# Mixer projections of a hybrid decoder trunk: five nearly equal blocks of columns in place of four of 512 and one of 16

## The diff under test

A second table of blocks, 416, 416, 416, 416 and 400 columns, is used by every mixer projection that runs through all five blocks. The samples are the last 16 columns of the last block. Engines that take blocks out of PSUM use the same table. In the pooling stage ScalarE now takes samples and the last 15 prompt rows out of the last block, ahead of its copy to the long buffer. The samples' columns are copied there too. Attention, its output projection and `out_blocks` keep the old table. In odd layers a block may now need two blocks of the normed input.

```diff
+MBLK = [(0, 416), (416, 416), (832, 416), (1248, 416), (1664, 400)]
...
-            def proj(w, col0, nk, src, t, name, blks=range(5), fresh=None):
+            def proj(w, col0, nk, src, t, name, blks=range(5), fresh=None, table=BLK):
 
                 n, wv = w
                 for bi in blks:
-                    t0, m = BLK[bi]
+                    t0, m = table[bi]
                     b = acc(t, *name, bi)
                     GRP[name, bi] = b
                     for kc in range(nk):
                         if fresh is not None:
-                            pe.wait_ge(*DV.at("h", fresh, bi, kc))
+                            for hb in range(t0 // 512, (t0 + m - 1) // 512 + 1):
+                                pe.wait_ge(*DV.at("h", fresh, hb, kc))
                         ins = pe.matmul(PSA[:, b, 0:m], lhsT=wv[:, kc, col0:col0 + 128], rhs=src[:, kc, t0:t0 + m],
                                         start=(kc == 0), stop=(kc == nk - 1))
                     ins.then_inc(*MM.inc(*name, bi))
...
-                        proj(w, jj * 128, 8, YA, DV, ("x", *name, pr * 2 + jj))
+                        proj(w, jj * 128, 8, YA, DV, ("x", *name, pr * 2 + jj), table=MBLK)
...
-                        for bi, (t0, n) in enumerate(BLK):
+                        for bi, (t0, n) in enumerate(MBLK):
                             b = GRP[("xa", j, cc), bi]
                             act.wait_ge(*MM.at("xa", j, cc, bi))
                             if bi == 4:
                                 if j and cc == 0:
+                                    act.wait_ge(*STO.at("xal", 0))
                                     act.wait_ge(*STO.at("xas", 0))
-                                act.activation(out=XAS[:, cc, :], in_=PSA[:, b, 0:n],
-                                               func=AF.Copy).then_inc(*AC.inc("xa", j, cc, bi))
-                                continue
-                            if bi == 3:
-                                if j and cc == 0:
-                                    act.wait_ge(*STO.at("xal", 0))
-                                act.activation(out=XAL[:, cc, :], in_=PSA[:, b, 497:512],
+                                act.activation(out=XAS[:, cc, :], in_=PSA[:, b, 384:400],
+                                               func=AF.Copy).then_inc(*AC.inc("xas", j, cc))
+                                act.activation(out=XAL[:, cc, :], in_=PSA[:, b, 369:384],
                                                func=AF.Copy).then_inc(*AC.inc("xal", j, cc))
                             act.activation(out=T0[:, 16 + t0:16 + t0 + n], in_=PSA[:, b, 0:n],
                                            func=AF.Copy).then_inc(*AC.inc("xa", j, cc, bi))
```

More of the change, by code:

```diff
@@ L402, in even_layer @@
                     for jj in range(2):
-                        proj(wg, jj * 128, 8, H, AC, ("gb", j, pr * 2 + jj))
+                        proj(wg, jj * 128, 8, H, AC, ("gb", j, pr * 2 + jj), table=MBLK)
                     wu = wcols(wab, 0, 8, 2 * D + pr * 256, 256)
                     for jj in range(2):
-                        proj(wu, jj * 128, 8, H, DV, ("u", j, pr * 2 + jj))
+                        proj(wu, jj * 128, 8, H, DV, ("u", j, pr * 2 + jj), table=MBLK)
                     memory_kv(i, pr)
@@ L411, in even_layer @@
                     for jj in range(2):
-                        proj(wx, jj * 128, 8, H, AC, ("xa", j, g * 2 + jj))
+                        proj(wx, jj * 128, 8, H, AC, ("xa", j, g * 2 + jj), table=MBLK)
                     wga = wcols(wab, 0, 8, D + g * 256, 256)
                     for jj in range(2):
-                        proj(wga, jj * 128, 8, H, AC, ("ga", j, g * 2 + jj))
+                        proj(wga, jj * 128, 8, H, AC, ("ga", j, g * 2 + jj), table=MBLK)
                     pm = weights(pmaps_d[j, g].rearrange("(kc p) d -> p kc d", p=128))
@@ L418, in even_layer @@
                     for jj in range(2):
-                        proj(pm, jj * 128, 2, TB, DV, ("ya", j, g * 2 + jj))
+                        proj(pm, jj * 128, 2, TB, DV, ("ya", j, g * 2 + jj), table=MBLK)
                 out_blocks(w_out_ab_d[j], 0, (i, 1), 2 * i + 1)
@@ L431, in odd_layer @@
                                 wcg = wcols(wc, 0, 8, 2 * D + c0, 256)
-                                proj(wcg, 0, 8, H, AC, ("cg", j, 0), [0], 2 * i)
+                                proj(wcg, 0, 8, H, AC, ("cg", j, 0), [0], 2 * i, MBLK)
                                 sums(2 * i, 3)
-                                proj(wcg, 0, 8, H, AC, ("cg", j, 0), [1], 2 * i)
+                                proj(wcg, 0, 8, H, AC, ("cg", j, 0), [1], 2 * i, MBLK)
                                 sums(2 * i, 4)
-                                proj(wcg, 0, 8, H, AC, ("cg", j, 0), [2], 2 * i)
+                                proj(wcg, 0, 8, H, AC, ("cg", j, 0), [2], 2 * i, MBLK)
                                 wxc = wcols(wc, 0, 8, 4 * D + c0, 256)
-                                proj(wxc, 0, 8, H, DV, ("xc", j, 0), range(3))
-                                proj(wcg, 0, 8, H, AC, ("cg", j, 0), [3, 4], 2 * i)
-                                proj(wxc, 0, 8, H, DV, ("xc", j, 0), [3, 4])
+                                proj(wxc, 0, 8, H, DV, ("xc", j, 0), range(3), table=MBLK)
+                                proj(wcg, 0, 8, H, AC, ("cg", j, 0), [3, 4], 2 * i, MBLK)
+                                proj(wxc, 0, 8, H, DV, ("xc", j, 0), [3, 4], table=MBLK)
                             else:
                                 wcg = wcg if jj else wcols(wc, 0, 8, 2 * D + c0, 256)
-                                proj(wcg, jj * 128, 8, H, AC, ("cg", j, fc))
+                                proj(wcg, jj * 128, 8, H, AC, ("cg", j, fc), table=MBLK)
                                 wxc = wxc if jj else wcols(wc, 0, 8, 4 * D + c0, 256)
-                                proj(wxc, jj * 128, 8, H, DV, ("xc", j, fc))
+                                proj(wxc, jj * 128, 8, H, DV, ("xc", j, fc), table=MBLK)
                             wbg = wbg if jj else wcols(wc, 0, 8, c0, 256)
-                            proj(wbg, jj * 128, 8, H, DV, ("bg", j, fc))
+                            proj(wbg, jj * 128, 8, H, DV, ("bg", j, fc), table=MBLK)
                             wgg = wgg if jj else wcols(wc, 0, 8, 6 * D + c0, 256)
-                            proj(wgg, jj * 128, 8, H, AC, ("gg", j, fc))
+                            proj(wgg, jj * 128, 8, H, AC, ("gg", j, fc), table=MBLK)
                         if half == 0:
```

## What the kernel has to compute

```python
def pool_sgu_mixer(h, ...):                       # even layers
    z = h @ w_in                                  # 1024 -> 5 * 1024: xa, ga, u, v, gb
    pooled = causal_multi_pool(ext, L, pos0)      # window mean minus the token, ext = context rows, xa
    ya = einsum('blgc,gcd->blgd', pooled, pool_maps) * pool_scale
    ya = ya * silu(ga)
    yb = u * chunk_spatial_mix(rms_norm(v), sgu_w, sgu_b) * silu(gb)
    return concatenate([ya, yb]) @ w_out, ext[:, -15:], vn

def short_conv_mixer(h, ...):                     # odd layers
    z = h @ w_in                                  # 1024 -> 4 * 2048: bg, cg, xc, g
    ext = concatenate([conv_buf, cg * xc])
    y = conv_w[0] * ext[:, 0:L] + conv_w[1] * ext[:, 1:L + 1] + conv_w[2] * ext[:, 2:L + 2]
    return (bg * y * silu(g)) @ w_out, ext[:, -2:]

for i in range(4):
    x = x + mixer_i(rms_norm(x)); x = x + cross_attend(rms_norm(x), k, v, w_q, w_o)
```

## The kernel as it stood

| | |
|---|---|
| time, median of 3 runs | 2972.88 us |
| the profiled execution | 2972.42 us, its span 2970.9 us on the slowest core |
| spans of the eight cores | 2957.1 to 2970.9 us |
| granted clock of TensorE, mean of a core | 0.978 to 0.991 |
| TensorE (PE) busy | 2787.0 us, 94%, 18544 matmuls |
| weight loads (PEld) busy | 1445.7 us, 49% |
| VectorE (DVE) busy | 1488.4 us, 50% |
| ScalarE (ACT) busy | 924.7 us, 31% |
| GpSimd (POOL) busy | 253.1 us, 9% |

### Profiler output for the unedited kernel

The page is one execution under the profiler, slowest core; times in us unless marked ns, Lnnn a source line. Parts: engine busy times, 40 slices in busy tenths (PEclk is TensorE's granted clock), DMA queues, the critical chain, the costliest instruction groups (busy, mean ns, idle before and its releaser), DMA issues.

```text
span 2970.9 us, 50142 instructions; the slowest of 8 cores (2957.1 to 2970.9 us)
## 1 busy us (share of the span) xinstructions
PE 2787.0 (94%) x18544; PEld 1445.7 (49%) x18544; DVE 1488.4 (50%) x2570; ACT 924.7 (31%) x1998; POOL 253.1 (9%) x348
## 2 busy tenths in 40 slices
PE   0699998999999999999989999989999999999997
PEld 0465443455454444445556554445544544444553
DVE  0543457546644444554654334664664443545556
ACT  1322022354322112235533112235532211223453
POOL 1001000010010000001100110001000100000010
PEclk7799999999999999999999999999999999999999
DMA  9026422485454423246752552247745541434485
GB/s 212 21 37 93 59 35 38 64 135 98 66 71 59 64 31 42 29 73 94 122 108 34 79 73 33 40 65 110 118 63 64 73 64 23 49 36 74 62 129 153
DMA packets 256027, 214.80 MB, mean 72 GB/s; under 512 B 10064, under 2 KB 229840, under 8 KB 255600
## 3 DMA queue, kind: packets, MB, share of 16 engines
q0 software_dynamic: 228608, 173.04, 42.7%
q1 hardware_dynamic: 27184, 38.55, 4.6%
HBM read 367.05 MB, written 19.62 MB: 130 GB/s over the span
## 4 chain that ended last, share of the span: by engine, by line
PE 89%; DVE 5%; SPq 2%; issue 1%; ACT 1%; DMA 1%; DVEq 0%; ACTq 0%
PE PSA L255 74%; PE PSA L362 4%; DVE TT L998 2%; PE PSA L270 2%; PE PSA L475 2%; PE PSA L497 2%; SPq L1238 1%; PE PSA L486 1%; DVE H L854 1%; PE PSA L331 1%; PE PSA L509 1%; PE PSA L340 1%; PE PSA L523 1%; DMA TT<-spoolt 1%; DVE TB L1010 1%
## 5 line engine op out<-in xcount | busy, mean ns | idle before, releaser
L255 PE MATMUL PSA<-H,WB 128*128 128x512 bf16 (+1 forms) x8704 | 1611.8, 343 | 9.8 <-ACT TT L728 3.7
L255 PEld LDWEIGHTS PSA<-H,WB 128*128 128x128 bf16 x8704 | 740.9, 97 | 843.1 <-issue 19.6
L255 PE MATMUL PSA<-YA,WB 128*128 128x512 bf16 (+1 forms) x3328 | 689.4, 363 | 14.9 <-DVE YA L1026 4.9
L255 PEld LDWEIGHTS PSA<-YA,WB 128*128 128x128 bf16 x3328 | 300.5, 97 | 356.6 <-issue 16.9
L630 ACT ACTIVATE H<-XP 128x512 bf16<-128x512 f32 (+1 forms) x296 | 179.0, 616 | 334.1 <-DVE XP L861 333.2
L861 DVE TENSOR_TENSOR XP<-PSA,XP 128x512 f32<-128x512 f32 x256 | 176.0, 689 | 191.6 <-PE PSA L255 190.7
L1045 DVE TENSOR_TENSOR TT<-PSA,TT 128x512 f32<-128x512 f32 (+1 forms) x160 | 90.7, 586 | 318.2 <-PE PSA L255 316.5
L854 DVE SCALAR_TENSOR_TENSOR H<-XP,GV,RS 128x512 bf16<-128x512 f32 x256 | 177.3, 744 | 44.8 <-ACT RS L625 40.8
L762 ACT ACTIVATE YA<-PSA 128x512 bf16<-128x512 f32 (+1 forms) x160 | 78.6, 513 | 282.8 <-PE PSA L255 282.8
L749 ACT ACTIVATE TT<-PSA 128x512 f32<-128x512 f32 (+1 forms) x160 | 78.4, 513 | 269.9 <-PE PSA L255 256.9
L885 DVE TENSOR_TENSOR XP<-PSA,XP 128x512 f32<-128x512 f32 (+1 forms) x160 | 91.1, 586 | 138.0 <-PE PSA L255 138.0
(11 more groups left out here) (128 smaller groups left out, 2010.0 us busy)
## 6 DMA issues: line engine op xcount, KB each, us to landing
TT<-ckt POOLq DMA_DIRECT2D x64, 512.0 KB, 11.5
TT<-cv POOLq DMA_DIRECT2D x64, 512.0 KB, 11.8
WB<-w_in_c POOLq DMA_DIRECT2D x64, 512.0 KB, 6.5
WB<-w_in_ab POOLq DMA_DIRECT2D x40, 512.0 KB, 10.2
XP<-xt SPq DMA_DIRECT2D x4, 2048.0 KB, 34.3
WB<-w_k POOLq DMA_DIRECT2D x16, 512.0 KB, 7.2
WB<-w_v POOLq DMA_DIRECT2D x16, 512.0 KB, 9.6
WB<-w_out_ab POOLq DMA_DIRECT2D x16, 512.0 KB, 5.4
```

Source lines behind the costliest of these rows:

```text
L255: ins = pe.matmul(PSA[:, b, 0:m], lhsT=wv[:, kc, col0:col0 + 128], rhs=src[:, kc, t0:t0 + m], start=(kc == 0), stop=(kc == nk - 1))
```

## Forecast, written ahead of the run

The prediction took TensorE to bound the kernel: 29 us gained over 228 groups, less 2 to 3 us lost again in the pooling stages, gave 2946 us, with a range of 2935 to 2959 us.

## Measured

The edit saved 0.78% of the run time.

The changed kernel takes 2948.74 us (median of six runs; five of them lie between 2946.13 and 2950.83). Against the kernel before on the same chip the ratio is 0.9922, with an interval of 0.99 to 0.9945: 16 to 30 us, some 23 us, are gained. The profiled execution took 2948.59 us, its span is 2947.1 us on the slowest core.

What follows compares the result with a forecast made beforehand.

Steps and rivals of the forecast that it cites:

- What bounds the kernel: Whole kernel: TensorE bounds it, busy 94% of the span, matmuls 89% of the chain; 98 ns weight loads fit under matmuls.
- The size of a group: Five-block projection group: 7.11 us before, 6.98 us after, from a fixed 2.6 ns a matmul and otherwise time by columns.
- The sum of 29 us for 228 groups: Projection groups, early output projections and short two-row groups: 228 x 0.126 = 29 us gained.
- What is lost again: Pooling stages: ScalarE's three copies delay VectorE's sums about 0.8 us, and TensorE waits longer; 2 to 3 us lost.
- The rival on the slower side: Pooled channels: equal blocks hold PSUM banks longer, 2 us at each of 16, 32 us, about 2976 us; no separate chance.
- The total: Whole kernel: 2946 us, a gain of 0.9%, range 2935 to 2959 us; chance of staying within 2% 0.95.

## Afterwards

### Why the prediction was right in the size of a group and short in what is lost

**Main cause of the outcome.** The kernel is bound by TensorE, and the block of 16 columns that the change removes was almost free: its eight matmuls took 7.11 - 4 x 1.727 = 0.20 us of a group's 7.11 us, 25 ns each. Spread over other blocks, its columns still cost 6.7 ns in each of eight matmuls, and the fifth block still costs the fixed 2.6 ns of a matmul: 8 x 9.3 ns = 0.07 us. What is saved is the floor under a very short matmul, 0.13 us a group: four groups went from 28.44 to 27.92 us. The proof is a kernel with blocks of 512, 512, 512, 448 and 80 columns: its four groups take 27.92 us as well, and it takes 2942.58 us, 0.9913 of before, where the change takes 2948.74 us, 0.9922. So the saving has nothing to do with blocks of equal length. Of a saving of 28.1 us in the stretches with new blocks the change kept 17.9; the other 5 us of its gain are mostly scatter elsewhere.

The Trainium skill, "TensorE: Matmul & The Clock Gate", section "Wait — 56ns, not 53.3ns?", states about 2.5 ns over the columns at 2.4 GHz and a floor of about 25 ns from start to start. The trace agrees: 216 ns at 512 columns, 176 at 416, 25 at 16.

**What bounds the kernel: right.** TensorE holds 89% of the chain before and after, and weight loads of 98 ns stay hidden under matmuls of 176 ns.

**The size of a group: right.** Forecast from the rows of before were 6.98 us a group; 27.92 / 4 = 6.98 us was measured. The sum of 29 us for 228 groups was right where TensorE alone sets the pace: the early output projections gained 1.03 us each (1.01 forecast), the second halves of the odd layers 3.5 and 3.9 us (3.7 by 0.126 us a group).

**What is lost again: wrong.** This is the step that failed. The forecast put 2 to 3 us on losses, all of them in the pooling stages, and nothing on the odd layers. Lost were 10.2 us of 28.1, four times as much.

- Heads of the odd layers, 5.6 us, not forecast at all, and the largest part. TensorE runs ahead there until all PSUM banks are full, while VectorE finishes the norm; a bank with 416 columns in it covers less time than one with 512, and the stall grew from 0.5 to 2.1 us. Blocks that straddle two blocks of the input also need two waits ahead of each matmul, which cost 1.2 us a layer: with one wait in place of two the stretch from layer 1's first gate copy to its first residual add fell from 234.1 to 232.9 us. With the first two groups of each odd layer back in old blocks the kernel took 2944.54 us in one run, and that stretch fell to 231.6 us.
- Pooling stages, 3.9 us. At equal clock a stage gained 0.4 to 0.8 us of the 1.9 that its groups save, so the waits cost some 2.5 us in both stages together. That is the size that was forecast. The stage's last groups run at the pace of VectorE's sums and ScalarE's copies: from the sums of the last pooled group to its small matmuls it is 28.13 us, and 28.05 before. The rest is the clock. A fall of the granted clock behind a wait some 90 us into the stage costs 1.2 to 1.5 us; it came in 8 of 16 passes (eight cores, two stages) before and in 14 of 16 after. The medians show none of this: 142.99 us before, 142.90 after.
- Gates of the even layers, 0.8 us. The traces point to the clock here too. The one core that ran the whole stretch of layer 0 at full clock took 125.71 us, the two such cores before 127.69: 2.0 us gained, all that 16 groups save. All other cores began the stretch at a lower clock, in layer 0 0.84 to 0.90 in its first 6 us before and 0.76 to 0.85 after.

**The rival on the slower side: the mechanism was real, in another place.** Banks that run out were priced at 32 us for the 16 pooled channels. In the pooling stages TensorE's wait for a bank grew by 3.9 us in all, 7.6 us against 3.7. What cost time is the same thing at the heads of the odd layers, where the stall grew by 1.6 us each.

**The total: near, and in part by luck.** Forecast were 2946 us and a gain of 27; measured were 2948.74 us and a gain of 23, inside the range. But the stretches that the change touches gained 17.9 us. The start of the kernel and the way from layer 1 to layer 2, in which the change has 0.6 us to gain, were 5.1 us shorter in this execution, 512.7 us against 517.8; in four other kernels that share them they took 513.5 to 517.3 us, so most of this share is scatter. The kernel before scatters by as much: 2971.16 and 2972.88 us in its first runs, 2965.79 to 2970.6 in five of seven runs beside the experiments.

### What to carry to other kernels

Before a short last block is merged into its neighbours, measure what it costs on the bound engine: here eight matmuls of 16 columns were 0.20 us of 7.11, and only 0.13 us of that could be won; a last block of 80 columns won all of it and kept the longer blocks. When blocks are resized, ask what each bank of PSUM covers in time: with a fixed number of banks, shorter blocks shorten TensorE's lead over the engines that empty them, and where these start late (after a norm, after a long sum) the stall grows. Count a gain only in stretches that the engine bounds; in the pooling stage less than half of the saving arrived. And before the median of a stretch is compared, look whether its cores ran at the same clock: here two kinds of cores, some 1.3 us apart, made a gain look like nothing.

### What the runs showed of the hardware that was not expected

- Waits that are already satisfied are not free once there are two ahead of each matmul: sixteen matmuls of 416 and 400 columns took 3.91 us with two waits each, and with one wait seventeen took 2.89 us, 0.244 against 0.170 us a matmul, at a granted clock of 1.00.
- Behind a stall of some 2 us the clock fell on some cores and not on others. In the kernel with one wait per matmul, five of eight cores ran the 3.4 us after a stall of 2.1 us in layer 3 at a granted clock of 0.50, which is 1.2 GHz (ten matmuls in place of twenty) and took 234.5 us for the stretch where the others took 232.8; the stall of 2.1 us in layer 1 of that kernel had no such effect on any core. In the pooling stages, behind a wait of 2.2 to 2.3 us, the clock fell in 8 of 16 passes of the kernel before and in 14 of 16 of the changed one, at 1.2 to 1.5 us each. The Trainium skill, "TensorE: Matmul & The Clock Gate", section "HAM oscillation — how this bites in real kernels", tells of waits after which TensorE starts cold again; here the same wait did so on some cores and not on others.
